# Two chunked recurrences: gate columns inside the groups of small products, one weight piece used elsewhere, products of zeros between the second chunk's solves

**Profile.** One profiled execution on the slowest core, in us unless ns is written; L12 is line 12 of the kernel. 1 busy time (PEld: TensorE's weight loads), 2 busy tenths in 40 slices (PEclk: granted clock), 3 DMA queues, 4 the chain that ended last, 5 costly groups with the idle time before them and its releaser, 6 DMA issues. The chain is left out here.

```text
span 3782.8 us, 48048 instructions
## 1 busy us (share of the span) xinstructions
PE 3675.5 (97%) x20650; PEld 2723.7 (72%) x20650; DVE 714.1 (19%) x1588; ACT 521.1 (14%) x1277; POOL 168.6 (4%) x155
## 2 busy tenths in 40 slices
PE   8999999999999999999999989999999999999999
PEld 6756677776567676765775767568888888888886
DVE  1012300101410136331002462320110101101001
ACT  1012300101300133231102322210000000000000
POOL 0000000000000003010011130010000000000000
PEclk9998999999899999899999998999999999999999
DMA  6422143333234331134334112458778777777773
GB/s 275 167 108 78 67 163 137 141 159 135 78 139 167 127 114 56 47 139 175 134 145 164 45 56 79 176 200 298 272 278 296 272 286 288 275 298 274 286 288 145
DMA packets 57356, 664.53 MB, mean 176 GB/s; under 512 B 7904, under 2 KB 8544, under 8 KB 11520
## 3 DMA queue, kind: packets, MB, share of 16 engines
q1 hardware_dynamic: 52704, 651.25, 45.3%
q10 hardware_dynamic: 4512, 11.24, 0.8%
HBM read 661.42 MB, written 1.05 MB: 175 GB/s over the span
## 5 line engine op out<-in xcount | busy, mean ns | idle before, releaser
L3571 PEld LDWEIGHTS psum<-arena,ring 128*128 128x128 f32 x7168 | 834.7, 191 | 104.0 <-issue 102.4
L3571 PE MATMUL psum<-arena,ring 128*128 128x128 f32 x7168 | 836.4, 274 | 1.4 <-DVE arena L3697 1.4
L613 PE MATMUL psum<-xT_norm,ring 128*128 128x256 f32 x3520 | 773.4, 381 | 0.0
L613 PEld LDWEIGHTS psum<-xT_norm,ring 128*128 128x128 f32 x3520 | 672.1, 191 | 113.4 <-issue 23.9
L3579 PE MATMUL psum<-ring,arena 128*128 128x512 f32 x896 | 420.3, 593 | 0.0
L624 PE MATMUL psum<-ring,arena 128*128 128x512 f32 x880 | 386.6, 592 | 0.0
L624 PEld LDWEIGHTS psum<-ring,arena 128*128 128x128 f32 x880 | 167.2, 190 | 187.0 <-issue 184.2
L3692 DVE TENSOR_TENSOR arena<-arena,psum 128x128 f32<-128x128 f32 x224 | 64.9, 290 | 1083.1 <-ACT arena L3654 1083.1
L672 DVE TENSOR_TENSOR arena<-arena,psum 128x256 f32<-128x256 f32 x110 | 46.3, 421 | 1064.6 <-ACT arena L653 1064.6
L3579 PEld LDWEIGHTS psum<-ring,arena 128*128 128x128 f32 x896 | 153.6, 191 | 110.9 <-issue 110.9
L3654 ACT ACTIVATE arena<-psum 128x128 f32<-128x128 f32 x224 | 62.3, 278 | 1142.8 <-PE psum L3571 1142.8
(11 more groups left out here) (542 smaller groups left out, 2833.5 us busy)
## 6 DMA issues: line engine op xcount, KB each, us to landing
ring<-in_moe_w SPq DMA_DIRECT2D x224, 1536.0 KB, 6.2
ring<-in_ffn_w SPq DMA_DIRECT2D x50, 3072.0 KB, 10.1
ring<-in_merge_w SPq DMA_DIRECT2D x16, 2048.0 KB, 8.4
ring<-in_feat_w SPq DMA_DIRECT2D x12, 2048.0 KB, 8.1
ring<-in_ffn_w SPq DMA_DIRECT2D x15, 1024.0 KB, 9.8
ring<-in_ev_in_w SPq DMA_DIRECT2D x4, 2048.0 KB, 7.8
ring<-in_od_in_w SPq DMA_DIRECT2D x4, 2048.0 KB, 8.3
ring<-in_merge_w SPq DMA_DIRECT2D x8, 1024.0 KB, 11.7
```

Of the source, the lines that this page charges most:

```text
L613: last = pe.matmul(prog.psum[:, t, m * S:(m + 1) * S], wm[:, k, t * P:(t + 1) * P], prog.xT[:, k, :], start=(k == 0), stop=(k == KT - 1))
L3571: last = pe.matmul(psum[:, s % 2, x * P:(x + 1) * P], m[:, x, i, :], xg[:, i, :], start=(i == 0), stop=(i == KT - 1))
```

**Starting point.**

| | before |
|---|---|
| median of 3 runs, us | 3791.98 (3787.92 to 3794.32) |
| profiled execution: its own time / its span, us | 3784.64 / 3782.8 |
| mean granted TensorE clock | 0.975 |
| TensorE (PE) busy | 3675.5 us (97%) |
| VectorE / ScalarE / GpSimd busy | 714.1 / 521.1 / 168.6 us |
| DMA | 664.53 MB, mean 176 GB/s |

**Computes.**

```python
def second_block(x, ...):
    for i in range(DEPTH):                      # two layers
        u = rms_norm(h, norm_mix_g[i])
        z = u @ w_in[i]
        z_rwkv, z_mla, z_gdn, z_gate = split_cols_2(z, (RWKV_IN, MLA_IN, GDN_IN, GATE_IN))
        ...
        o_a, v_first = rwkv7_branch(...)        # 8 heads of 64, recurrence over 256 tokens
        o_b = mla_branch(...)                   # causal attention
        o_c = gdn_branch(...)                   # chunked delta rule, triangular solve
        g_a, g_b, g_c = jnp.split(jax.nn.sigmoid(z_gate), N_BRANCH, axis=-1)   # 256 x 3072
        merged = (g_a * (o_a @ w_br_rwkv[i]) + g_b * (o_b @ w_br_mla[i])
                  + g_c * (o_c @ w_br_gdn[i]))
        h = h + merged @ w_out[i]
        ...
```

**Change tried.** It splits one 512-wide gate piece into two 256-wide ones and reorders the pieces. `chains` computes 80 columns instead of 64 (piece 5 is new there, and its load starts after the first `second_to_32`), and `join_branches` computes 16 columns of 256 fewer. Gate columns are issued inside `first_to_32` (every 4 of 16 steps) and `second_to_32` (every 2 steps in the first chunk, every 4 in the second). Between the products of the second chunk `keep_busy(n)` issues n matmuls of bf16 zeros into PSUM bank 3, 10 in a layer. Piece 8 is loaded after the fifth gate tile, and the gates of the join are computed in another order.

```diff
 def merge_chunks(w_gate, branches, w_out):
-    gates = [(0, 256), (D, 256), (256, 256), (D + 256, 256), (2 * D, 512), (512, 256), (768, 256), (D + 512, 512), (2 * D + 512, 512)]
+    gates = [(0, 256), (D, 256), (D + 256, 256), (256, 256), (2 * D, 512), (512, 256), (768, 256), (D + 512, 256), (D + 768, 256),
+             (2 * D + 512, 512)]
...
 def chains(prog, layer, kept, o, merge_weights):
+    zeros = prog.const("zero").bitcast(BF16)[:, 0:P]
-    gate_bank = lambda n: psum[:, (4, 5, 4, 7, 4, 5)[n], :]
+    gate_bank = lambda n: psum[:, (4, 5, 4, 5, 7, 4, 5)[n], :]
...
             for i in range(4):
                 merge_weights.start(sp, i)
+            sp.wait_ge(second_32, 4)
+            merge_weights.start(sp, 5)
             sp.wait_ge(r_made, R_MADE["y0"])
             sp.wait_ge(g_made, G_MADE["y0"])
-            for i in (4, 5, 6):
+            for i in (4, 6, 7):
                 merge_weights.start(sp, i)
+            sp.wait_ge(gate_sum, 5)
+            merge_weights.start(sp, 8)
...
+            def keep_busy(n):
+                for _ in range(n):
+                    pe.matmul(psum[:, 3, :], zeros, spread(zeros.unsqueeze(1), 4, P), start=True, stop=True)
...
             def first_to_32(c):
                 for j in range(16):
+                    if j % 4 == 0 and j:
+                        fill(1)
...
             def second_to_32(c):
                 for j in range(16):
+                    if j % (2, 4)[c] == 0 and j:
+                        fill(1)
...
-            columns, late_columns = iter(range(4 * COLUMNS)), iter(range(2 * KT))
+            columns, late_columns = iter(range(5 * COLUMNS)), iter(range(2 * KT))
...
-            fill(1)
+            fill(2)
             for q in range(4):
                 repeat_row(next(again), 1)
+                fill(1)
                 turn(q)
                 fill(1)
...
             second_to_64(0)
-            fill(2)
+            fill(3)
...
             r_rhs_first()
             g_u(0)
-            fill(1)
             first_to_32(1)
             fill(2)
             r_u(0, 2)
-            fill(1)
             second_to_32(1)
-            fill(1)
+            pe.wait_ge(joined_128, 1)
+            keep_busy(2)
             g_out(0)
             fill(1)
+            keep_busy(2)
             r_out_first()
-            fill(2)
+            fill(1)
+            keep_busy(1)
             first_to_64(1)
             fill(1)
+            keep_busy(1)
             g_state_product()
+            keep_busy(2)
+            second_to_64(1)
             fill(1)
-            second_to_64(1)
-            fill(2)
+            keep_busy(1)
             r_state()
-            fill(2)
+            fill(1)
+            keep_busy(1)
             first_to_128(1, 0)
             first_to_128(1, 1)
-            fill(2)
+            fill(3)
             r_rhs_second()
...
 class MergeWeights(Weights):
-        places = (low[0], 3 * unit, low[1], 4 * unit, 0, 3 * unit, 2 * unit, unit, 0,
-                  2 * unit, 3 * unit, unit, 0, 2 * unit)
+        places = (low[0], 3 * unit, 4 * unit, low[1], 0, 4 * unit, 2 * unit, 3 * unit, 4 * unit, unit,
+                  0, 3 * unit, unit, 2 * unit, 0)
...
 def join_branches(...):
+    late_gates = [(x, b) for x in (1, 2, 0) for b in range(TB)]
...
             def gate(m):
-                j, x, b = tiles[6 + m]
+                x, b = late_gates[m]
-                for piece, at in ((5, 0), (6, S)) if x == 0 else ((6 + x, 0),):
+                for piece, at in (((6, S),), ((7, 0), (8, S)), ((9, 0),))[x]:
```

More of the change, by code:

```diff
@@ L1755, in gate_column @@
                 tile, b, k = n // COLUMNS, n % COLUMNS // KT, n % KT
-                w = merge_weights.buffer(tile).rearrange("p (k n) -> p k n", k=KT)
+                piece = (0, 1, 2, 3, 5)[tile]
+                w = merge_weights.buffer(piece).rearrange("p (k n) -> p k n", k=KT)
                 if n % COLUMNS == 0:
@@ L1759, in gate_column @@
                         pe.wait_ge(gamma_done, 12 + 4 * tile)
-                    elif tile == 2:
-                        pe.wait_ge(squashed, 1)
+                    elif tile < 4:
+                        pe.wait_ge(squashed, tile - 1)
                     else:
                         pe.wait_ge(joined_128, 2)
-                    merge_weights.wait(pe, tile)
+                    merge_weights.wait(pe, piece)
                 last = pe.matmul(gate_bank(tile)[:, b * S:(b + 1) * S], prog.xT[:, k, b * P:(b + 1) * P], w[:, k, :],
@@ L1779, in late_column @@
                     merge_weights.wait(pe, 4)
-                last = pe.matmul(gate_bank(4 + b), prog.xT[:, k, b * P:(b + 1) * P], w[:, k, :], start=(k == 0), stop=(k == KT - 1))
+                last = pe.matmul(gate_bank(5 + b), prog.xT[:, k, b * P:(b + 1) * P], w[:, k, :], start=(k == 0), stop=(k == KT - 1))
                 if k == KT - 1:
                     last.then_inc(gate_sum, 1)
+            def keep_busy(n):
+                for _ in range(n):
+                    pe.matmul(psum[:, 3, :], zeros, spread(zeros.unsqueeze(1), 4, P), start=True, stop=True)
             def turn(q):
@@ L1788, in turn @@
                 elif q >= 6:
-                    pe.wait_ge(squashed, 9 - q)
+                    pe.wait_ge(squashed, q - 3)
                 for j in range(4):
@@ L1941, in g_carry @@
                 pe.wait_ge(g_state_ready, 1)
-                pe.wait_ge(squashed, 4)
+                pe.wait_ge(squashed, 5)
                 for x_, at in ((1, 0), (0, S)):
@@ L2107, in squash @@
                 act.wait_ge(gate_sum, tile + 1)
-                if tile < 4:
-                    out = gate_pairs[tile % 2][:, :, tile // 2 * S:(tile // 2 + 1) * S]
-                    act.activation(out, gate_bank(tile).rearrange("p (b n) -> p b n", b=TB), ACT.Sigmoid).then_inc(squashed, 1)
+                if tile < 5:
+                    pair, at = ((0, 0), (1, 0), (1, S), (0, S), (2, 0))[tile]
+                    act.activation(gate_pairs[pair][:, :, at:at + S], gate_bank(tile).rearrange("p (b n) -> p b n", b=TB), ACT.Sigmoid)\
+                       .then_inc(squashed, 1)
                 else:
-                    act.activation(gates[tile], gate_bank(tile), ACT.Sigmoid).then_inc(squashed, 1)
+                    act.activation(gates[tile - 1], gate_bank(tile), ACT.Sigmoid).then_inc(squashed, 1)
             for k in range(4):
@@ L2120, in _ @@
             copy_first_32(0)
+            squash(2)
             join_32(0)
@@ L2123, in _ @@
             join_64(0)
-            squash(2)
+            squash(3)
             copy_turned(4)
@@ L2141, in _ @@
             copy_first_128(1, 1)
-            squash(3)
+            squash(4)
             take_r("rhs1", paired(rhs[:, 0]), parities(2))
             take_r("u1", u[:, 0], heads_v(psum[:, 0, :]))
-            squash(4)
+            squash(5)
             take_r("y1", paired(heads_v(r_y[:, 1, :])), parities(2, S))
-            squash(5)
+            squash(6)
         @ph.block.gpsimd
@@ L2395, in __init__ @@
         self.gates = [of_r[1], of_r[3], *of_bk, of_r[0], of_r[2], *of_g]
-        at = self.r_tok_at + 3 * BANK
+        at = self.r_tok_at
         self.gate_pairs = [prog.arena[:, a:a + TB * n].rearrange("p (b n) -> p b n", b=TB)[:, :, 0:BANK]
-                           for a, n in ((at, 2 * BANK), (self.bk_at, BANK))]
+                           for a, n in ((at + 3 * BANK, 2 * BANK), (self.bk_at, BANK), (at + 2 * BANK, 2 * BANK))]
         ring = RingMemory(prog)
@@ L3077, in __init__ @@
         low = [prog.arena[:, free_at + i * unit // 2:free_at + (i + 1) * unit // 2] for i in range(2)]
-        places = (low[0], 3 * unit, low[1], 4 * unit, 0, 3 * unit, 2 * unit, unit, 0,
-                  2 * unit, 3 * unit, unit, 0, 2 * unit)
+        places = (low[0], 3 * unit, 4 * unit, low[1], 0, 4 * unit, 2 * unit, 3 * unit, 4 * unit, unit,
+                  0, 3 * unit, unit, 2 * unit, 0)
         flat, pieces, at = prog.inp[f"merge_w{layer}"], [], 0
         for i, place in enumerate(places):
-            n = P * unit // (2 if i in (0, 1, 2, 3, 5, 6) else 1)
+            n = P * unit // (2 if i < 9 and i != 4 else 1)
             pieces.append((flat[at:at + n].rearrange("(p c) -> p c", p=P), place))
@@ L3139, in _ @@
         def _(sp):
-            weights.start(sp, 7)
-            weights.start(sp, 8)
-            sp.wait_ge(gate_sum, TB)
             weights.start(sp, 9)
             weights.start(sp, 10)
[L3145 to L3148, removed]
+            for n in range(3):
+                sp.wait_ge(gate_sum, TB * (n + 1))
+                weights.start(sp, 11 + n)
             if small_loads:
@@ L3152, in _ @@
             sp.wait_ge(branch_sum, 8)
-            weights.start(sp, 13)
+            weights.start(sp, 14)
             sp.wait_ge(branch_sum, 10)
@@ L3238, in branch @@
                 if b == 0:
-                    weights.wait(pe, 9 + x)
+                    weights.wait(pe, 10 + x)
```

(12 more changed lines are left out.)

**Outcome.** The kernel needs nearly the same time, 0.34% less.

| | before | changed |
|---|---|---|
| median of 20 runs, us | 3789.95 (3773.46 to 3797.16) | 3778.76 (3756.60 to 3797.43) |
| ratio of the two, 95% interval | | 0.9966 (0.9954 to 0.9978) |
| profiled execution: its own time / its span, us | 3784.64 / 3782.8 | 3777.58 / 3775.8 |
| mean granted TensorE clock in it | 0.975 | 0.979 |

The change made the kernel 0.34% faster, about 13 us. One execution of the changed kernel (7060 us, at a mean clock of 0.803) was disturbed: it counts in the median of 20 and is left out of everything else (the median of the other 19 is 3777.6 us).

The account below looks back on a forecast made before the run. TensorE, ending last at reduced clock in the small-product stretches, was taken as the bound; -38 (clock) - 6 (holes) + 8.6 (zeros) + 8 (copy waits) + 12 (remaining half clock), rounded to -20 us, gave 3771 us, range 3752 to 3788.

Parts of the forecast that it names:

- TensorE is what ends last here, and a full clock would give back 38 us, of which 12 stay lost: Small-product stretches of both layers, clock 0.80 and 0.72: full clock returns 15.6 + 22.4 us; about 12 us stays or comes later.
- The clock falls because of the holes of 2.07 to 2.37 us inside the groups of small products, and the gate columns inside the groups cure that: Second group of small products: clock drops follow issue-only holes; 7 and 3 gate columns of 0.44 us go into those groups.
- The move of 16 columns cancels: +7.1 us here, -7.1 us in the joining: Small-product stage computes 16 more gate columns a layer, +7.1 us; branch joining computes 16 fewer at full clock, -7.1 us.
- The filled holes give 6 us: Four groups: about 2.2 us each from filled holes, less what three columns (1.3 us) don't cover; 6 us in all.
- The zeros cost up to 8.6 us: Ten products of zeros a layer, 512 columns each, at most 0.43 us each: up to 8.6 us.
- The prediction's last step: The summed terms, -38 - 6 + 8.6 + 8 + 12, were rounded for cheaper zeros to -20 us.
- New waits for copies cost 8 us: Waits for copies by ScalarE and VectorE that half clock hid: about 4 us a layer, 8 us in the sum.
- Slower, if the clock follows the groups rather than the holes: Clock falls anyway with the groups of small products; zeros and waits paid at half clock, 3797 us; chance of slower 0.09.

**Why the prediction was right in sign and size, and wrong in its reason.**

It forecast 3771 us from 3792, that is 21 us faster; measured was 0.9966 (0.9954 to 0.9978), about 13 us faster, inside the range and on the side of faster. The main cause of the outcome is the granted clock of TensorE. "Half clock" below is the time of a run at 1.2 GHz in the whole program, from its mean clock; "full-clock time" is the mean time less half of it. Over the timed runs half clock fell from 203 to 154 us (the 203 from 30 runs of the kernel before beside later experiments), worth (203 - 154) / 2 = 24.5 us, while the full-clock time rose from 3689.3 to 3699.8 us, 10.5 us. The difference, 14 us, is the gain; its split into the two is good to some 5 us.

And the cause of the better clock is the 16 gate columns a layer that the change brings into the stage of small products from the joining, with the new places of the second chunk's columns (a gate column is one product of 128x128 weights against 256 columns, 0.44 us at full clock). That part alone, without products of zeros and with no column inside a group of small products, took 3753.8 us, a ratio of 0.9911 (0.9890 to 0.9932). The change's two other parts give more than half of that back.

Step by step:

- "TensorE is what ends last here, and a full clock would give back 38 us, of which 12 stay lost." Right in size. 38 - 12 = 26 us was forecast, 24.5 measured. The Trainium skill, page "TensorE: Matmul & The Clock Gate", section "HAM oscillation — how this bites in real kernels", prices half clock in the same way, as the throttled time x (1 - 1.2/2.4). The runs nearly agree: from the kernel before to the one with the columns moved alone that would be (202 - 129) / 2 = 36.5 us, and their mean times differ by 34.4; among the runs of the kernel before the time rises by 0.38 to 0.42 us for each us at half clock, among those of the changed one by 0.48.
- "The clock falls because of the holes of 2.07 to 2.37 us inside the groups of small products, and the gate columns inside the groups cure that." This is the step that failed. Three columns put inside each second group of the kernel before (that which doubles the blocks to 32), with the holes there cut to at most 0.8 us, gave 0.9989 and 199 us of half clock for 203; in the first layer 22 us at 0.50 still followed right behind the group. The changed kernel with the columns taken out of the groups again and put behind them was as fast (0.9953 against 0.9966), with its holes of up to 2.5 us. What went with a long or a short fall was what TensorE ran directly behind the second chunk's group: with one gate column or none, and then products of 64 columns, the clock was low for 20 to 24 us in seven of eight layers traced, with three gate columns for 3 to 7 us in six of six. In the kernels with three, the columns ahead of the group had moved too; where only two products of zeros were added behind it, the falls were 7 and 10 us. The reading of the trace was also incomplete: 20 of the 75 us of half clock in the two stages before follow no hole in a group but a wait of 1.51 us for copies of the first chunk. One more gate column ahead of that wait cuts it to 1.1 us, and the fall stood there in one of ten layers traced with the 16 columns and in seven of ten without.
- "The move of 16 columns cancels: +7.1 us here, -7.1 us in the joining." Right as a sum of work (the joining took 57.2 us in the first layer before and 50.4 after, up to the first branch product, and the full-clock time of the move alone is 2 us above that of before), and that is why the part that mattered most was passed over. The 16 columns alone, the second chunk's order left as it was, gave 0.9949; the order alone 0.9984.
- "The filled holes give 6 us." Not found: with the holes filled the full-clock time moved by 1 us, from 3689.3 to 3688.4, and with the move in place from 3691.1 to 3692.0.
- "The zeros cost up to 8.6 us." Right in size: 8.5 us when put into the kernel before, 7.8 us in the changed one. In the changed kernel's timeline the 20 take 0.22 to 0.31 us each, 5.3 us in all; the rest is not accounted for. The prediction's last step, taking 5 us off because zeros might be cheaper, was wrong by the timed runs; its own sum, without that, was -15.4 us, close to the 13 measured.
- "New waits for copies cost 8 us." Hardly: the move alone rose by 2 us in full-clock time.
- "Slower, if the clock follows the groups rather than the holes." Half of it came true. The clock does fall behind groups without a long hole, but with enough work behind the group the fall was short.

So the nearness of the number is luck. The clock came back by about as much as forecast, but by another part of the change; and the forecast's costs without the clock, -6 + 8.6 + 8 = 10.6 us, match the 10.5 measured although two of their three terms (the holes and the copies) were off by about 6 us each, in opposite directions.

What the zeros do to the clock depends on what stands around them. In the kernel before they cut half clock by 19 us and so paid for themselves (0.9999). Added to the kernel with the move alone they made it slower, 0.9953 for 0.9911, with 157 us of half clock for 129. In the traces two products of zeros directly behind the second chunk's group went with a short fall there or none, in eight of eight layers. But in two of the four layers traced with zeros and the 16 columns together (one of the changed kernel, one with its columns behind the groups) a hole of 2.2 us stood at a new place, behind the state product of the first recurrence, and the clock was low for 44 and 48 us behind it, although three gate columns followed within 3 us. No trace without zeros has that hole. Whether the zeros bring it about was not tested.

The columns inside the groups did likewise, 0.9945 for 0.9911 and 158 us for 129; these two intervals, 0.9920 to 0.9970 and 0.9890 to 0.9932, just overlap, so that the harm of the columns inside is likely and not shown beyond doubt. That they took large products away from behind the group, where they go with short falls, is the explanation that fits the runs before and was not tested by itself.

**What to carry to other kernels.**

Look at the granted clock behind each cluster of tiny matmuls, not only at the holes in it: here work that had to be done anyway was worth most behind the cluster and ahead of a short wait, and bringing it in from a stage that runs at full clock was a gain although the sum of work stayed the same. That is no rule for every place: behind another hole three columns did not end the fall. Time each part of a compound change alone; here one part was worth 0.9% and the other two together took more than half of it back. Read each low stretch from its own start, as they need not all have the cause of the first one looked at. Where a run's time follows its mean clock (here with a correlation of -0.99), a single trace is one draw, and the mean clock over all timed runs says what a change does.

**What the runs showed of the hardware.**

- TensorE stays at half clock while it is 100% busy: 40 us in one stretch of the changed kernel, behind a hole of 2.19 us, and 22 us in the changed kernel without zeros, mostly in products of 64 columns and small ones, with waits of 1.08 and 0.48 us just ahead of it and a hole of 1.28 us some 4 us earlier. The Trainium skill, page "TensorE: Matmul & The Clock Gate", section "A second HAM failure mode: psum-queue depth-cycling", tells of clocks that oscillate because the engine idles briefly between groups of matmuls. The traces here agree as far as they go: waits of 1.08 and 0.48 us stood ahead of a fall of 24 us. But nearly the same idle times (1.24, 1.12 and 0.48 us) stood in the changed kernel without a fall.
- In the stages of small products half clock came in falls of 3 to 10 us, of 20 to 24 us and, twice, of 44 and 48 us. Behind the same group it was 20 to 24 us with one gate column behind the group and 3 to 7 us with three (0.44 us each at full clock, 0.98 at half).
- Inside or close behind dense streams of tiny products stand holes of 1.1 to 3.4 us in which the engine waits for nothing that the profile shows. They change place from kernel to kernel: a group of 32x32 products had one of 3.4 us in both layers of one kernel and none in another with the same order of products in this chunk. Columns placed inside a group cut its longest hole from over 2 us to at most 1.1 us, without making the full-clock time shorter by more than 1 us.
- A bf16 product of zeros, 128x128 against 512 columns, took 0.22 to 0.31 us of TensorE at full clock, by what followed it. Behind the hole of 2.19 us it did not keep the clock from falling.
